# A 31-tap depthwise convolution as banded matmuls on quads of tokens, its norm token-major, and a low-rank gate in four column groups

## The chip, the cores and the metric

The kernel runs on eight cores of one Trainium2 chip, every core with its own part of the batch. The time is the device time of the slowest core in microseconds (us), the median over runs. TensorE is called PE, VectorE DVE, ScalarE ACT, GpSimd POOL and SyncE SP, as the profile does.

## The reference

One inference step of two layers. A layer projects x to the inputs of four mixers, concatenates their outputs, applies w_out, and follows with a feed-forward part; both parts end in a residual and a LayerNorm. The two mixers that matter here are the gated linear attention, for its forget gate, and the convolution module:

```python
log_a = jax.nn.log_sigmoid((z_lr @ b_gate_w2 + b_gate_b).astype(jnp.float32)) / GATE_TAU   # z_lr: rank 16
...
c_a, c_g = jnp.split(z_c, 2, axis=-1)
c_full = jnp.concatenate([hist_c.astype(x.dtype), c_a * jax.nn.sigmoid(c_g)], axis=1)
y_c = jax.nn.silu(layer_norm(causal_dwconv(c_full, c_conv_w) + c_conv_b, c_ln_g, c_ln_b))  # 31 taps, 256 channels
...
y = jnp.concatenate([y_a, y_b, y_c, y_d], axis=-1) @ w_out
x = layer_norm(ALPHA * x + y); x = layer_norm(ALPHA * x + jnp.square(relu(x @ w_ff1)) @ w_ff2)
```

## The kernel before

A core has one prompt sequence of 2048 tokens and 16 samples of 8 tokens (128 tokens). The prompt is cut into four super-blocks S of 512 tokens; S = 2 also carries the sample tokens. The work is ordered layer by layer: S0 to S3 of layer 0, then S0 to S3 of layer 1. Each (S, layer) has a mixer stage, `emit_M` (called M0 to M7 in that order), and a stage `emit_F` (F0 to F7) with w_out, LayerNorm, four halves of the feed-forward part, and LayerNorm. Activations are kept feature-major (channels on partitions) in `xbM` and `ymix`.

The order of each engine's instructions is not written by hand. All operations are collected; a list scheduler with modelled costs (`Prog.schedule`) lays them out as one first-in-first-out list per engine. A window number makes M(i+1) share a window with F(i), and an operation given by `P.either` may go to ACT or to DVE, as the scheduler chooses. An operation waits for the last writers and readers of the buffer keys that it names. All of them are issued through one helper, so that the profile gives the same line (36) for nearly every instruction; the text below goes by buffer names.

Weights of layer 0 are loaded by POOL, whose DMA converts f32 to bf16, into `mring` (two slots, `mr0` and `mr1`) and `fring` (three slots, with `lng1` as a fourth at the start); SP stores each converted slice to `wc` in DRAM, from where later super-blocks reload it. Four PSUM banks serve M, four serve F.

In `mixer_c` the convolution of a prompt tile is, for each half of 128 channels, 31 matmuls: the stationary operand is a diagonal 128x128 matrix of one tap (`diagC`), the moving operand 512 tokens of the gated input `gCb`, shifted by the tap. Bias, square and bf16 copy follow on ACT or DVE; sums over the 256 channels are four ones-matmuls; then Ln and Exp for the inverse root, four DVE passes and two Silu.

The gate multiplies x by 16 columns of the projection (eight matmuls 128x16 by 512 tokens, into `zlr`), then by `gw2` (16x128, f32). `gw2` is loaded by one SP DMA at the first super-block of each layer. After it stand Exp, Ln, a scan, two Exp and the scaled queries and keys.

Of the kernel before, what the change touches and what calls it, by code (L numbers as in the profile page):

```python
# [8 lines left out]
F32 = mybir.dt.float32  # L9
# [8 lines left out]
NCV = 77  # L18
# [10 lines left out]
WCOLS = 4224  # L29
LEAD = {"sp": 45000.0, "pool": 60000.0}  # L30
# [352 lines left out]
def build_program():  # L383
    nc = bass.Bass("TRN2", target_bir_lowering=False)
# [20 lines left out]
    gw2_d = din("gw2", [2, 16, 128])  # L405
    dln_d = din("dln", [2, 2, 256])
# [30 lines left out]
    with st:  # L437
# [14 lines left out]
        mring = [mk("mr%d" % i, WCOLS, BF16) for i in range(2)]  # L452
# [4 lines left out]
        diagC = mk("diagC", 62 * 128, BF16)  # L457
# [16 lines left out]
        stC = mk("stC", 2 * 2 * 30, BF16)  # L474
# [148 lines left out]
        P.dve(I("memset", stC.c(0, 120), 0.0), (), stC.k(), 120)  # L623
# [25 lines left out]
        def emit_M(S, l):  # L649
# [70 lines left out]
            if S == 0:  # L720
                cload(gw2, DAP(gw2_d, l * 16 * 128, [[128, 16], [1, 128]]), parts=16)
# [250 lines left out]
            def mixer_c():  # L972

                w4, nco4, _ = w_load("M", S, l, 3)
                if S == 0:
                    for j in range(2):
                        for (k0, k1) in ((0, 8), (8, 16), (16, 24), (24, 31)):
                            P.dve(I("tensor_tensor", diagC.ap((j * 31 + k0) * 128, [[128, k1 - k0], [1, 128]]),
                                    ident32.ap(0, [[0, k1 - k0], [1, 128]]),
                                    cvec.ap(l * NCV + 9 + j * 31 + k0, [[1, k1 - k0], [0, 128]]), ALU.mult),  # L980
                                  ident32.k() + cvec.k(), diagC.k((j * 31 + k0) * 128, (j * 31 + k1) * 128), (k1 - k0) * 128)
                LC = 30 + nP + (16 * 38 if has_s else 0)
                first = S == 0 and l == 0
# [7 lines left out]
                cb16 = ar.carve(2 * 512, BF16)
                csq = ar.carve(2 * 512, BF16)
                ar2 = Arena(0, hbuf, "hbuf") if first else ar
                mean = ar2.carve(512, F32)
                msq = ar2.carve(512, F32)
                rstd = ar2.carve(512, F32)
                if first:
                    sgt2 = [ar2.carve(512, F32) for _ in range(2)]
                for j in range(2):
                    P.dve(I("tensor_copy", gCb.c(j * LC, 30), stC.c((l * 2 + j) * 30, 30)), stC.k(), gCb.k(j * LC, j * LC + 30), 30)  # L1000
                if has_s:
                    stc_st = cv32
                    P.dma("sp", stc_st.ap(0, [[256, 4], [1, 256]], parts=120), DAP(stc_d, l * 480 * 256, [[256, 120], [120 * 256, 4], [1, 256]]),
                          [], stc_st.k(), dkey="stc", nbytes=480 * 1024)
                    for grp in range(4):
                        for j in range(2):
                            pb = mbank()
                            P.pe([tr(pb.c(0, 120), stc_st.ap(grp * 256 + j * 128, [[1, 128]], parts=120), ident32.ap(0, [[1, 120]], parts=120), 120, True)],
                                 stc_st.k(grp * 256, grp * 256 + 256) + ident32.k(), pb.k())
                            evac(gCb.ap(j * LC + 30 + nP + grp * 4 * 38, [[38, 4], [1, 30]]), pb.ap(0, [[30, 4], [1, 30]]), pb.k(),  # L1010
                                 gCb.k(j * LC + 30 + nP, j * LC + 30 + nP + 16 * 38), 120)
# [3 lines left out]
                for (t0, n, kind) in TT:  # L1015
# [17 lines left out]
                    for j in range(2):  # L1033
# [5 lines left out]
                        P.dve(I("scalar_tensor_tensor", cview(gCb, j, LC, 30, t0, n, kind, shift=30), tview(sgt, 0, n, kind), 1.0,  # L1039
                                tview(ca32, j * NT + t0, n, kind), ALU.add, ALU.mult), sgt.k() + kca, kcv(gCb, j, LC, 30, t0, n, kind, 30, 30), n)  # L1040
# [3 lines left out]
                        if kind == "s":  # L1044
                            P.dve(I("scalar_tensor_tensor", cst.c(j * 158 + 30, 128), sgt.c(0, 128), 1.0, ca32.c(j * NT + t0, 128), ALU.add, ALU.mult),
                                  sgt.k() + kca, cst.k(), 128)
                if not last:
                    for j in range(2):
                        P.dve(I("tensor_copy", stC.c((l * 2 + j) * 30, 30), gCb.c(j * LC + nP, 30)),
                              gCb.k(j * LC + nP, j * LC + nP + 30), stC.k(), 30)  # L1050
                for (t0, n, kind) in TT:
                    for j in range(2):
                        pb = mbank()
                        P.pe([mm(tview(pb.f, 0, n, kind), diagC.c((j * 31 + k) * 128, 128), cview(gCb, j, LC, 30, t0, n, kind, shift=k),
                                 n, k == 0, k == 30) for k in range(31)],
                             diagC.k(j * 31 * 128, (j + 1) * 31 * 128) + kcv(gCb, j, LC, 30, t0, n, kind, 0, 30), pb.k())
                        P.either(I("activation", cv32.c(j * 512, n), pb.c(0, n), AF.Identity, bias=cv(71 + j), scale=1.0),
                                 I("tensor_scalar", cv32.c(j * 512, n), pb.c(0, n), cv(71 + j), None, ALU.add),
                                 pb.k() + cvec.k(), cv32.k(j * 512, j * 512 + n), n)
# [6 lines left out]
                    p1 = mbank()
                    P.pe([mm(p1.c(0, n), onesb.c(0, 128), cb16.c(j * 512, n), n, j == 0, j == 1) for j in range(2)],
                         onesb.k() + cb16.k(), p1.k())
                    p2 = mbank()
                    P.pe([mm(p2.c(0, n), onesb.c(0, 128), csq.c(j * 512, n), n, j == 0, j == 1) for j in range(2)],  # L1070
                         onesb.k() + csq.k(), p2.k())
                    inv = 1.0 / 256.0
                    P.either(I("activation", mean.c(0, n), p1.c(0, n), AF.Copy, scale=inv),
                             I("tensor_scalar", mean.c(0, n), p1.c(0, n), inv, None, ALU.mult), p1.k(), mean.k(), n)
# [347 lines left out]
```

How the kernel before makes its waits and increments, by code:

```python
            def body(eng):  # L307
                waited = {}
                for op in prog.ops[ename]:
                    need = {}
                    for d in op.edges:
                        if d.dkey is not None:
                            s = prog.dsem[d.dkey]
                            v = 16 * d.didx
                            k = ("d", d.dkey)
                        else:
                            s = prog.esem[d.eng]
                            v = d.cnt
                            k = ("e", d.eng)
                        if need.get(k, (None, 0))[1] < v:
                            need[k] = (s, v)
                    for k, (s, v) in need.items():
                        if waited.get(k, 0) >= v:
                            continue
                        eng.wait_ge(s, v)
                        waited[k] = v
                    for f in op.fns:
                        ins = f(eng)
                    if op.dkey is not None:
                        ins.then_inc(prog.dsem[op.dkey], 16)
                    elif op.signal:
                        ins.then_inc(prog.esem[ename], 1)
                if ename == "sp":
                    for k, lst in prog.dkeys.items():
                        v = 16 * len(lst)
                        if waited.get(("d", k), 0) < v:
                            eng.wait_ge(prog.dsem[k], v)
```

## Time and profile before

| what | value |
|---|---|
| median of the runs | 1847.22 us (3 runs, 1836.33 to 1866.7) |
| span of the profiled execution, slowest core | 1829.2 us (cores 1805.4 to 1829.2) |
| PE busy | 1639.9 us, 9496 matmuls |
| DVE, ACT, POOL busy | 869.9, 772.8, 128.6 us |

The profile holds one execution. Its own time outside the span is not given, so that the span stands beside the median of the other runs. Busy shares are averages over stages with different limits; the rows by stage below are cut at the first w_out matmul of each F.

### The profile page before, as it was taken

The numbers are of one execution on the slowest core, as the hardware profiler recorded it, in microseconds if no ns is written. First come the engines' busy times: TensorE is split into PE (matmuls) and PEld (weight loads), VectorE is DVE, ScalarE is ACT, GpSimd is POOL, SyncE is SP. The second block draws the span as 40 slices with busy tenths as digits, with TensorE's granted clock in tenths as the row PEclk, the third lists the DMA queues.
The fourth block names the chain that finished last, engine by engine and source line by source line (L and its number), as shares of the span: only waits on it lengthen the run. The fifth ranks groups of instructions, "written<-read, shape, count | busy, mean of one in ns | idle before, by whom it ended". The sixth has DMA issues, their size and how long they took to land.

```text
span 1829.2 us, 28411 instructions; the slowest of 8 cores (1805.4 to 1829.2 us)
## 1 busy us (share of the span) xinstructions
PE 1639.9 (90%) x9496; PEld 869.8 (48%) x9654; DVE 869.9 (48%) x1925; ACT 772.8 (42%) x1426; POOL 128.6 (7%) x151
## 2 busy tenths in 40 slices
PE   5699977959899789999899989999999989997996
PEld 2345433436454354554544454456545555453542
DVE  4546304385336633457423573257554763249224
ACT  3253344444255433455434552455425563244423
POOL 1101100010001000000100000000000000001000
PEclk9899988989899899999999999999999999999998
DMA  9999996756989646798599943545444523335342
GB/s 185 214 200 193 189 236 142 214 173 133 164 224 203 195 76 157 174 194 242 115 193 238 209 176 133 189 162 178 136 130 168 196 89 100 124 116 172 128 138 92
DMA packets 107342, 305.96 MB, mean 167 GB/s; under 512 B 15760, under 2 KB 68016, under 8 KB 82992
## 3 DMA queue, kind: packets, MB, share of 16 engines
q1 hardware_dynamic: 58752, 252.31, 42.6%
q0 software_dynamic: 48448, 51.84, 23.1%
q8 instruction: 79, 1.29, 0.3%
q14 instruction: 63, 0.52, 0.1%
HBM read 307.76 MB, written 76.48 MB: 210 GB/s over the span
## 4 chain that ended last, share of the span: by engine, by line
PE 73%; DMA 15%; DVE 4%; issue 4%; ACT 2%; POOL 1%; DVEq 0%; POOLq 0%; SPq 0%; ACTq 0%
PE pst L36 73%; DMA s_fr<-w_ff 4%; DMA s_fr<-wc 4%; DVE s_acc L36 1%; DVE scr L36 1%; DMA wc<-s_mr 1%; DMA wc<-s_fr 1%; DMA s_mr<-w_in 1%; DMA scr<-stc 1%; DMA s_mr<-wc 1%; DMA xb<-s_castb 1%; POOL scr L36 1%; DMA yp<-s_acc 1%; ACT scr L36 0%; DVE s_fst L36 0%
## 5 line engine op out<-in xcount | busy, mean ns | idle before, releaser
L36 PE MATMUL pst<-s_xbF,s_fr 128*128 128x512 bf16 (+2 forms) x3033 | 503.2, 322 | 35.8 <-DMA s_fr<-w_ff 10.9
L36 PE MATMUL pst<-s_fr,s_hbuf 128*128 128x512 bf16 x2054 | 469.0, 382 | 18.0 <-DMA s_fr<-w_ff 6.5
L36 PEld LDWEIGHTS pst<-s_xbF,s_fr 128*128 128x128 bf16 x3072 | 282.2, 100 | 231.1 <-issue 46.6
L36 DVE SCALAR_TENSOR_TENSOR s_acc<-s_acc,pst 128x512 f32<-128x512 f32 x340 | 233.1, 686 | 296.1 <-PE pst L36 292.7
L36 PEld LDWEIGHTS pst<-s_fr,s_hbuf 128*128 128x128 bf16 x2112 | 204.8, 98 | 261.6 <-issue 30.1
L36 ACT ACTIVATE s_sring<-pst 128x512 f32<-128x512 f32 (+2 forms) x303 | 152.4, 505 | 341.6 <-PE pst L36 337.2
L36 PE MATMUL pst<-s_xbM,s_mr 128*128 128x512 bf16 (+3 forms) x1248 | 250.7, 349 | 5.7 <-ACT s_xbM L36 1.6
L36 ACT ACTIVATE scr<-pst 128x512 f32<-128x512 f32 (+10 forms) x228 | 114.9, 514 | 208.1 <-PE pst L36 199.4
L36 DVE SCALAR_TENSOR_TENSOR s_acc<-s_acc,s_fst,s_lng 128x1024 f32<-128x1024 f32 x136 | 173.2, 1280 | 10.7 <-POOL s_fst L36 9.7
L36 ACT ACTIVATE s_hbuf<-s_sring 128x512 bf16<-128x512 f32 (+2 forms) x305 | 159.7, 526 | 36.7 <-DVE s_sring L36 9.9
L36 PEld LDWEIGHTS pst<-s_xbM,s_mr 128*128 128x128 bf16 (+1 forms) x1280 | 114.0, 98 | 123.5 <-issue 15.3
L36 PE MATMUL pst<-s_fr,s_ymix 128*128 128x512 bf16 x502 | 122.3, 390 | 13.9 <-ACT pst L36 5.7
L36 ACT ACTIVATE pst<-s_acc 128x512 f32<-128x512 f32 x136 | 81.3, 598 | 107.7 <-DVE s_acc L36 102.7
L36 PE MATMUL pst<-scr,s_diagC 128*128 128x512 bf16 (+1 forms) x609 | 117.6, 348 | 0.6
L36 ACT ACT_TABLE_LOAD x53 | 68.0, 1283 | 61.3 <-PE pst L36 26.3
L36 PEld LDWEIGHTS pst<-s_fr,s_ymix 128*128 128x128 bf16 x512 | 49.9, 100 | 75.0 <-issue 23.5
L36 PEld LDWEIGHTS pst<-scr,s_diagC 128*128 128x128 bf16 x620 | 56.6, 97 | 59.9 <-issue 0.4
L36 POOL TENSOR_TENSOR s_fst<-s_fst,s_cNH 128x1 f32<-128x1 f32 x68 | 43.9, 645 | 577.9 <-DVE s_fst L36 577.9
L36 DVE TENSOR_SCALAR s_sring<-pst 128x128 f32<-128x128 f32 (+2 forms) x81 | 30.9, 384 | 95.0 <-PE pst L36 79.8
L36 POOL TENSOR_TENSOR scr<-scr,s_cNH 128x8 f32<-128x8 f32 (+2 forms) x25 | 38.6, 1544 | 531.5 <-DVE scr L36 531.5
L36 DVE TENSOR_TENSOR scr<-pst,scr 32x128 f32<-32x128 f32 (+4 forms) x120 | 49.7, 415 | 51.1 <-POOL scr L36 25.7
L36 PE MATMUL pst<-s_mr,s_xbM 128*128 128x256 bf16 x512 | 66.4, 278 | 6.0 <-DMA s_mr<-w_in 5.5
(128 smaller groups left out, 1075.6 us busy)
## 6 DMA issues: line engine op xcount, KB each, us to landing
s_fr<-wc SPq DMA_DIRECT2D x126, 1024.0 KB, 6.1
s_mr<-wc SPq DMA_DIRECT2D x28, 1024.0 KB, 8.2
wc<-s_fr SPq DMA_DIRECT2D x18, 1024.0 KB, 11.8
wc<-w_ff POOLq DMA_DIRECT2D x16, 1024.0 KB, 25.3
s_fr<-w_ff POOLq DMA_DIRECT2D x14, 1024.0 KB, 27.1
x<-s_acc SPq DMA_DIRECT2D x17, 512.0 KB, 11.6
s_acc<-x SPq DMA_DIRECT2D x17, 512.0 KB, 6.2
s_acc<-xp SPq DMA_DIRECT2D x16, 512.0 KB, 10.8
```

Of the source, the lines that this page charges most:

```text
L36: return lambda e: getattr(e, name)(*a, **k)
```

## The change

The convolution is laid out differently. The 512 tokens of a tile are split into 128 quads of four tokens. For a group of 32 channels, the buffer `qb` holds on partition 32 q + ch the tokens 4 i + q (i over the quads). One matmul then takes as stationary operand the 128 partitions (4 phases x 32 channels) by 128 quads, shifted by d quads, and as moving operand a banded 128x128 matrix `convW` that maps four input phases to four output phases. Nine such shifts cover 31 taps; eight channel groups make 72 matmuls of 128 columns. The output has quads on partitions and (channel group, output phase, channel) along the free axis. Bias and LayerNorm are now done there with bn_stats and bn_aggr, a POOL power, and passes with the gain and offset along the free axis (`cln`); one Silu of 1024 elements, eight PE transposes and one copy bring the result back to `ymix`. Filling `qb` takes 32 copies of 32 partitions x 128 elements per tile (eight groups, four phases). `convW` is built once per layer by eight DVE products from `e32` and `wq`. The samples do the same with 32 quads.

The gate's eight matmuls are placed in four column groups of 32 columns, two rounds each; the second matmul has 128 partitions in place of 16. `gw2` is zeroed on 128 partitions by DVE and loaded by four DMAs, to partitions 0, 32, 64 and 96. `mring` slots are 16 columns longer, and a memset by DVE fills these. The scratch for POOL's DMA descriptors is 8192 bytes in place of the default.

```diff
-    nc = bass.Bass("TRN2", target_bir_lowering=False)
+    nc = bass.Bass("TRN2", target_bir_lowering=False, dynamic_dma_scratch_size=8192)
...
+        P.dve(I("memset", gw2.c(0, 128), 0.0), (), gw2.k(), 128)
+        for b_ in mring:
+            P.dve(I("memset", b_.c(WCOLS, 16), 0.0), (), b_.k(WCOLS, WCOLS + 16), 16)
...
-                cload(gw2, DAP(gw2_d, l * 16 * 128, [[128, 16], [1, 128]]), parts=16)
+                for g in range(4):
+                    P.dma("sp", gw2.c(0, 128, parts=16, p0=32 * g), DAP(gw2_d, l * 16 * 128, [[128, 16], [1, 128]]), [], gw2.k(),
+                          dkey=("gw2", g))
...
-                mm_fm(w0, nco0, 512, 16, t0, n, pb, k20)
+                P.pe([mm(pb.c(0, n, parts=32, p0=32 * g), w0.ap((g * 2 + h) * nco0 + 512, [[1, 32]]),
+                         xbM.c((g * 2 + h) * XS + t0, n), n // 4, h == 0, h == 1) for h in range(2) for g in range(4)],
...
-                P.pe([mm(pb.c(0, n), gw2.c(0, 128, parts=16), zlr.c(t0, n, parts=16), n, True, True, True)],
+                P.pe([mm(pb.c(0, n), gw2.c(0, 128), zlr.c(t0, n), n, True, True, True)],
...
-                        P.dve(I("scalar_tensor_tensor", cview(gCb, j, LC, 30, t0, n, kind, shift=30), tview(sgt, 0, n, kind), 1.0,
-                                tview(ca32, j * NT + t0, n, kind), ALU.add, ALU.mult), sgt.k() + kca, kcv(gCb, j, LC, 30, t0, n, kind, 30, 30), n)
+                        m = n // 4
+                        P.dve(I("scalar_tensor_tensor", gq[j].ap(0, [[m, 4], [1, m]]), sgt.ap(0, [[1, 4], [4, m]]), 1.0,
+                                ca32.ap(j * NT + t0, [[1, 4], [4, m]]), ALU.add, ALU.mult), sgt.k() + kca, gq[j].k(), n)
...
+                        for g2 in range(4):
+                            for q in range(4):
...
+                                dst = qp(4 * j + g2, 8, m, q, kind)
+                                P.either(I("activation", dst, src, AF.Copy), I("tensor_copy", dst, src), gq[j].k(),
+                                         kq(4 * j + g2, kind), m, 0.3)
...
-                        P.pe([mm(tview(pb.f, 0, n, kind), diagC.c((j * 31 + k) * 128, 128), cview(gCb, j, LC, 30, t0, n, kind, shift=k),
-                                 n, k == 0, k == 30) for k in range(31)],
...
+                        P.pe([mm(pb.c(gi * 128, 128, parts=m), qp(4 * hb + gi, d, m, 0, kind, 128),
+                                 convW.c(((4 * hb + gi) * NTAP + d) * 128, 128), 128, d == 0, d == NTAP - 1)
+                              for gi in range(4) for d in range(NTAP)],
...
+                        P.dve(I("tensor_tensor", cv.ap(hb * 128, [[32, 4], [256, 4], [1, 32]], m), pb.ap(0, [[128, 4], [32, 4], [1, 32]], m),
+                                cln.ap(hb * 128, [[32, 4], [0, 4], [1, 32]], m), ALU.add), pb.k() + cln.k(), cv.k(), 512)
+                    for q in range(4):
+                        P.dve(I("bn_stats", bst.c(q * 6, 6, m), cv.c(q * 256, 256, m)), cv.k(q * 256, q * 256 + 256), bst.k(), 256)
+                        P.dve(I("bn_aggr", mv.c(q * 2, 2, m), bst.c(q * 6, 6, m)), bst.k(), mv.k(), 50)
+                    P.dve(I("tensor_scalar", rs.c(4, 4, m), mv.ap(1, [[2, 4]], m), 1.0, EPS, ALU.mult, ALU.add), mv.k(), rs.k(), 4)
+                    P.pool(I("tensor_tensor", rs.c(0, 4, m), rs.c(4, 4, m), cNH.c(0, 4, m), ALU.pow), rs.k() + cNH.k(), rs.k(), 4)
+                    for q in range(4):
...
+                        P.dve(I("scalar_tensor_tensor", v_, v_, mv.c(q * 2, 1, m), cln.c(256, 256, m), ALU.subtract, ALU.mult),
...
+                        P.dve(I("scalar_tensor_tensor", v_, v_, rs.c(q, 1, m), cln.c(512, 256, m), ALU.mult, ALU.add),
...
+                    P.act(I("activation", yb.c(0, 1024, m), cv.c(0, 1024, m), AF.Silu), cv.k(), yb.k(), 1024, AF.Silu)
+                    P.pe([tr(pb.b.c((j * 4 + q) * m, m), yb.c(q * 256 + j * 128, 128, m), identb.c(0, m, m), m)
+                          for j in range(2) for q in range(4)], yb.k() + identb.k(), pb.k())
```

The scheduler sees other costs and keys, and so the engines' lists move. On SP, at the start of the program, the stores of converted weights into `wc` stood in this order before, with the one load of `gw2` ahead of all the constants (`dwst` goes into `lng1`, which is used as staging there):

```order
L36 DMA s_gw2<-gw2 16x128
...
L36 DMA s_dbias<-dbt 128x4x128
L36 DMA wc<-s_mr0 128x4224
L36 DMA s_mr0<-wc 128x4224
L36 DMA wc<-s_mr1 128x4096
L36 DMA wc<-s_fr0 128x4096
L36 DMA wc<-s_fr1 128x4096
L36 DMA s_lng0<-lnv 128x2048
```

On SP at the same place in the changed program:

```order
L38 DMA s_gw2<-gw2 16x128
...
L38 DMA s_cln<-cln 128x768
L38 DMA s_lng0<-lnv 128x2048
L38 DMA wc<-s_fr0 128x4096
L38 DMA s_gw2<-gw2 16x128
L38 DMA wc<-s_mr0 128x4224
L38 DMA s_gw2<-gw2 16x128
L38 DMA wc<-s_mr1 128x4096
L38 DMA s_gw2<-gw2 16x128
L38 DMA wc<-s_fr1 128x4096
```

Three of the four loads of `gw2` now stand between stores, the load of `lnv` stands ahead of them, and `fr0` is stored first.

On PE at the start of M0 the gate's second matmul (`gw2`) stood before the projections on `mr1` and `fr0`:

```order
L36 MATMUL pst<-s_xbM0,s_mr0 16x512 x8
L36 MATMUL pst<-s_mr0,s_xbM0 128x256 x8
L36 MATMUL pst<-scr,s_gw2 128x512
L36 MATMUL pst<-s_xbM0,s_mr0 128x512 x8
L36 MATMUL pst<-s_mr0,s_xbM0 128x256 x8
L36 MATMUL pst<-s_xbM0,s_mr0 128x512 x8
L36 MATMUL pst<-s_xbM0,s_mr1 128x512 x32
L36 MATMUL pst<-s_xbM0,s_fr0 128x512 x32
L36 MATMUL pst<-scr,s_diagA 128x512 x3
L36 MATMUL pst<-s_identb,scr 128x128 x4
```

On PE at the same place in the changed program:

```order
L38 MATMUL pst<-s_xbM0,s_mr0 32x512 x8
...
L38 MATMUL pst<-s_xbM0,s_mr1 128x512 x24
L38 MATMUL pst<-s_xbM0,s_fr0 128x512 x16
L38 MATMUL pst<-scr,s_diagA 128x512 x3
L38 MATMUL pst<-scr,s_gw2 128x512
L38 MATMUL pst<-scr,s_diagA 128x512 x3
L38 MATMUL pst<-s_xbM0,s_mr0 128x512 x8
L38 MATMUL pst<-s_xbM0,s_mr1 128x512 x8
L38 MATMUL pst<-s_xbM0,s_fr0 128x512 x16
L38 MATMUL pst<-s_identb,scr 128x128 x4
```

The matmul on `gw2` moved behind 40 of the projections' matmuls, and 35 others stand between it and the transposes of the keys (`s_identb,scr`).

On PE in the window of F4 (layer 1, with M5) the two halves of the convolution stood between feed-forward matmuls (`s_fr`), and the ones-matmuls behind them:

```order
L36 MATMUL pst<-s_fr0,s_hbuf 128x512 x8
L36 MATMUL pst<-scr,s_diagC 128x512 x31
L36 MATMUL pst<-s_fr0,s_hbuf 128x512 x24
...
L36 MATMUL pst<-scr,s_diagC 128x512 x31
L36 MATMUL pst<-s_xbF,s_fr2 128x512 x16
L36 MATMUL pst<-scr,s_onesb 128x512 x4
```

On PE in the same window of the changed program:

```order
L38 MATMUL pst<-s_convW,scr 128x128 x36
L38 MATMUL pst<-s_xbF,s_fr2 128x512 x16
L38 MATMUL pst<-s_convW,scr 128x128 x36
L38 MATMUL pst<-s_fr0,s_hbuf 128x512 x32
L38 MATMUL pst<-s_fr1,s_hbuf 128x512 x8
L38 MATMUL pst<-s_mr0,s_xbM1 128x256 x8
L38 MATMUL pst<-s_fr1,s_hbuf 128x512 x8
L38 MATMUL pst<-s_identb,scr 128x128 x8
```

The halves still have feed-forward work between and behind them; the ones-matmuls are gone, and the transposes of the result stand 56 matmuls behind the second half.

## Rows read from the trace of the kernel before

**Rows 1.** Page, part 1: busy time, share of the span, instructions.

```profile
span 1829.2 us, 28411 instructions; the slowest of 8 cores (1805.4 to 1829.2 us)
...
PE 1639.9 (90%) x9496; PEld 869.8 (48%) x9654; DVE 869.9 (48%) x1925; ACT 772.8 (42%) x1426; POOL 128.6 (7%) x151
```

**Rows 2.** Busy time by stage: stretch, length, engines' busy us, PEclk, DMA share, GB/s.

```profile
0.00:119.00 119.00, 77.17 (x442) 40.56 (x450) 51.47 (x108) 42.78 (x60) 14.97 (x20) 0.93 1.05 200
119.00:366.00 247.00, 218.62 (x1224) 113.08 (x1244) 95.06 (x212) 99.44 (x172) 20.84 (x24) 0.95 0.89 195
366.00:581.00 215.00, 187.57 (x1095) 101.82 (x1111) 113.40 (x268) 94.11 (x179) 20.76 (x22) 0.93 0.79 178
581.00:825.00 244.00, 223.94 (x1373) 121.66 (x1392) 121.05 (x261) 103.64 (x205) 16.59 (x20) 0.96 0.71 161
825.00:1035.00 210.00, 192.40 (x1032) 97.91 (x1049) 94.59 (x200) 93.73 (x164) 18.01 (x19) 0.97 0.84 196
1035.00:1233.00 198.00, 189.19 (x1055) 97.70 (x1071) 96.56 (x208) 87.66 (x153) 8.82 (x11) 0.99 0.52 173
...
1439.00:1662.00 223.00, 214.93 (x1323) 117.39 (x1344) 110.78 (x250) 94.66 (x189) 9.81 (x13) 0.98 0.36 124
```

**Rows 3.** Chain of waits in F0: start us, us, what.

```profile
192.91 36.20 DMA s_fr<-w_ff
...
244.36 43.48 DMA s_fr<-w_ff
```

**Rows 4.** Timelines of M0 (60 to 145) and F0: start, us, engine, instruction [idle before].

```profile
65.36 0.69 DVE L36 TENSOR_TENSOR scr<-pst,scr 128x512 bf16<-128x512 f32 x1 [6.42 <-POOL scr L36]
...
88.06 0.41 PE L36 MATMUL pst<-s_wsT,s_xbF 128*64 128x128 bf16 x8 [0.38 <-DVE s_xbF L36]
...
92.19 13.57 PE L36 MATMUL pst<-scr,s_diagC 128*128 128x512 bf16 x61
...
107.62 0.90 PE L36 MATMUL pst<-scr,s_onesb 128*128 128x512 bf16 x3 [0.33 <-ACT scr L36]
...
113.24 1.89 PE L36 MATMUL pst<-s_xbM,s_mr 128*16 128x512 bf16 x8
...
236.26 6.87 PE L36 MATMUL pst<-scr,s_diagC 128*128 128x512 bf16 x30
```

**Rows 5.** Costliest groups by form, PE: busy us, mean ns of one.

```profile
L36 PEld LDWEIGHTS pst<-scr,s_diagC 128*128 128x128 bf16 x620 | 56.6, 97 | 59.9 <-issue 0.4
...
L36 PE MATMUL pst<-scr,s_diagC 128*128 128x128 bf16 x124 | 8.8, 230 | 0.0
```

**Rows 6.** Groups by form, the other engines.

```profile
L36 DVE TENSOR_TENSOR scr<-pst,scr 32x128 f32<-32x128 f32 x64 | 18.3, 286 | 5.7 <-DVE scr L36 1.0
...
L36 ACT ACTIVATE s_hbuf<-s_sring 128x128 bf16<-128x128 f32 x36 | 11.0, 308 | 4.7 <-DVE s_sring L36 1.5 <-DVE scr L36 1.3
```

**Rows 7.** PE's waits from 1035 to 1662 us: us, times, longest.

```profile
PE pst L36 <- DVE scr L36: 8.5, 6, 4.7
```

**Rows 8.** Timeline of M0 from 0 to 65 us.

```profile
3.49 0.50 SPq L36 DMA_DIRECT2D s_gw<-gw  x1
...
20.66 1.69 SPq L36 DMA_DIRECT2D wc<-s_mr  x1
...
27.61 1.12 PE L36 MATMUL pst<-scr,s_gw 16*128 16x512 f32 x2
...
39.14 0.68 DVE L36 SCALAR_TENSOR_TENSOR scr<-pst,scr 128x512 bf16<-128x512 f32 x1
...
52.27 0.39 PE L36 MATMUL pst<-s_identb,scr 128*128 128x128 bf16 x4
```

**Rows 9.** DMA issues, 0 to 70, then 740 to 800: KB, us to landing.

```profile
wc<-s_mr SPq DMA_DIRECT2D x1, 1056.0 KB, 20.8
...
s_gw<-gw SPq DMA_DIRECT2D x1, 8.0 KB, 11.1
...
s_gw<-gw SPq DMA_DIRECT2D x1, 8.0 KB, 14.1
```

More of the change, by code:

```diff
@@ L451, in build_program @@
         fring = [mk("fr%d" % i, 4096, BF16) for i in range(3)]
-        mring = [mk("mr%d" % i, WCOLS, BF16) for i in range(2)]
+        mring = [mk("mr%d" % i, WCOLS + 16, BF16) for i in range(2)]
         lngs = [mk("lng%d" % i, 2048, F32) for i in range(2)]
@@ L983, in mixer_c @@
+                LG = LQ + (160 if has_s else 0)
                 first = S == 0 and l == 0
                 ar = Arena(14 * 1024 if first else 0)
+                ar2 = Arena(0, hbuf, "hbuf") if first else ar
                 ca32 = ar.carve(2 * NT, F32)
-                gCb = ar.carve(2 * LC, BF16)
+                qb = ar.carve(8 * LG, BF16)
                 cst = ar.carve(2 * 158, F32)
-                if not first:
-                    sgt2 = [ar.carve(512, F32) for _ in range(2)]
-                cv32 = ar.carve(2 * 512, F32)
@@ L991, in mixer_c @@
[L991 to L1000, printed above, removed]
@@ L1001, in mixer_c @@
-                if has_s:
[L1002 to L1011, printed above, removed]
+                sgt_ = ar.carve(1024, F32)
@@ new lines, in mixer_c, with qp @@
+                sgt2 = [sgt_.sub(512 * j, 512) for j in range(2)]
+                gq = [ar2.carve(512, BF16) for _ in range(2)]
+                cv = ar2.carve(1024, F32)
+                yb = ar2.carve(1024, BF16)
+                bst = ar2.carve(4 * 6, F32)
+                mv = ar2.carve(4 * 2, F32)
+                rs = ar2.carve(4 * 2, F32)
+                def qp(g, base, n, q, kind, parts=32):
+                    if kind == "p":
+                        return qb.ap(g * LG + base, [[1, n]], parts, 32 * q)
+                    return qb.ap(g * LG + LQ + 16 * base, [[1, n]], parts, 32 * q)
@@ L1053, in mixer_c @@
+                    for hb in range(2):
                         pb = mbank()
-                        P.pe([mm(tview(pb.f, 0, n, kind), diagC.c((j * 31 + k) * 128, 128), cview(gCb, j, LC, 30, t0, n, kind, shift=k),
-                                 n, k == 0, k == 30) for k in range(31)],
[L1056 to L1059, printed above, removed]
@@ L1066, in mixer_c @@
[L1066 to L1074, printed above, removed]
@@ L1353, in _cvec, with _wq @@
     return out
+def _wq(inp):
+    cw = np.asarray(inp["c_conv_w"], np.float32)
+    out = np.zeros((2, 4, 32, 8, NTAP, 4), np.float32)
+    for d in range(NTAP):
+        for q in range(4):
+            for q2 in range(4):
+                k = 4 * d + q - q2 - 2
+                if 0 <= k < 31:
+                    out[:, q, :, :, d, q2] = cw[:, k].reshape(2, 8, 32).transpose(0, 2, 1)
+    return np.ascontiguousarray(out.reshape(2, 128, 8 * NTAP * 4))
 def _dbt(inp):
```

102 lines of the change are left out of this document (61 added, 41 removed).

## The prediction

> **What bounds the kernel now.** I read the busy times first [rows 1]: TensorE works 1639.9 of 1829.2 us, twice any other engine. That share is an average, so next came the busy times by stage [rows 2], cut at the first w_out matmul of every F. M(i+1) runs inside window i+1 beside F(i), so the stages that hold a convolution are M0 (alone, 0 to 119 us) and the windows of F0 to F6. In F4 and F6 (the last two rows; F5 between them is no different) PE is busy 189.19 of 198 and 214.93 of 223 us, and the DMA engines 0.52 and 0.36: PE is the bound. In F1 and F2 PE has 87 and 92%, the DMA 0.79 and 0.71: mostly PE. In F0 and F3 the DMA engines stand at 0.89 and 0.84. F0 waits for weights: its chain of waits runs 36.20 us and again 43.48 us through a load of a feed-forward slice, with 15.2 us between them [rows 3]. M0 keeps PE busy for 77.17 of 119 us; its timeline shows a chain of small steps and of first loads.
>
> **The convolution on PE.** Before, a prompt tile takes 62 matmuls of 512 columns: 13.57 us in one run [rows 4]. After, it takes 72 of 128 columns, each with weights of its own. The nearest row is the old sample convolution, also 128 columns with fresh 128x128 weights: 8.8 us for 124, or 0.071 us each [rows 5]. So 72 x 0.071 = 5.1 us, 8.5 us less. The four ones-matmuls go: three took 0.90 us, four 1.2 at that pace, less what overlaps, so 1.0. The gate's eight full matmuls of 1.89 us become two rounds of four column groups. The nearest row for column groups is the spatial gating's eight with 64 columns, 0.41 us, about 0.05 each where one alone needs more; two rounds at the full row's 0.24 give 0.5 to 0.6, a gain of 1.3 (bounds: 0, if groups run one after another, and 1.65, if all eight take one step). Eight transposes are added, of 128 columns too, 8 x 0.071 = 0.6 us. Sum per prompt tile: 8.5 + 1.0 + 1.3 - 0.6 = 10.2 us less. The samples' convolution goes from 62 to 72 matmuls of the same 0.071, +0.7 us, which the gate of that tile about gives back.
>
> **Beside PE.** The new norm replaces two bias passes, squares, copies, Ln, Exp and their ACT table loads. It adds per tile two 512-element adds, four bn_stats and bn_aggr, a POOL power, eight 256-element passes and one Silu of 1024: about as many operations as go. What is really new are 32 copies of 32 x 128; similar small operations take 0.308 us on ACT and 0.286 on DVE [rows 6], so 32 x 0.3 = 9.6 us per tile. The order puts 25 of them on ACT in most tiles. In a window ACT works about 94 of 210 us and DVE about 100 [rows 2], and PE waits for DVE only 8.5 us in all of 1035 to 1662 us [rows 7]; I cost the copies at 0, hidden by that idle time. In M1 to M7 the second half's matmuls and F's own matmuls lie around the chain copies, convolution, norm, transposes. Without that cover a copy on the path costs its 0.3 us (a rival below). A rule of the Trainium skill speaks against this part: "VectorE: DVE Perf Modes", The TRN2 errata, says that small operations between SBUF operands pay a fixed extra per instruction, and asks for tiles of 512 elements or more. It would make the 32 copies cost several times one operation on the same data; it prices engine time, and whether that is late at PE is left to the waits.
>
> **What counts, stage by stage.** F4 to F6: 3 x 10.2 less about 1 for the share that PE idles there, -30. F1 and F2: -8 each, -16, as PE has about 90% and the rest of a gain runs into the next load. F0, bound by its loads: only what PE puts between two loads counts. The chain holds one half of the convolution there, 6.87 us [rows 4], which becomes 2.6, and the gate: -6 (bounds 0 and -10). F3: -5, half a tile, since its DMA share is 0.84 (bounds 0 and -10). M4 reloads the gate weights in four steps, below: +2 (bounds 0 and +10).
>
> **M0 and the gate's weights.** This is where the change can lose. Before, gw2 is one SP DMA issued at 3.49 us that lands after 11.1 [rows 8, 9]. The fp32 gate matmul starts at 27.61. After, four loads write disjoint groups of partitions but one buffer key, so each waits for the one before, and the gate matmul for the fourth. They stand between 1 MB stores into wc, each of which waits for a POOL load. The first such store took 20.8 us to land [rows 9], and a 1 MB load (lnv) now stands ahead of them too. Load 2 is issued behind the store of fr0 at the first weight's landing, 20.66 by the old store's issue. Behind that store it lands near 42 to 49; loads 3 and 4 each go behind one more store. At a third of a store to a whole one each (8 to 20 us), the fourth lands at 58 to 88; I take 66: 46 for the second and about 10 us for each of the other two, since little else is in that queue by then. By the row for the load alone (11.1 us; the one of layer 1 took 14.1 [rows 9]) three in a row from 20.66 end at 54 to 63.
> Queued behind the gate matmul on PE are 35 matmuls of projections and then the transposes of k. Behind the gate's result are Exp, Ln, scan, Exp and the product that ran at 39.14 before, 11.5 us after the gate, and the transposes, which ran at 52.27 [rows 8]. So these now start at 66 + 13 = 79, 27 us later. From the transposes to the convolution at 92.19 were 39.9 us. In them lie 6.42 us in which DVE waits for POOL [rows 4]; POOL has that time in the later schedule, so about 33 remain, and the convolution starts at 112. The stage's rest, 26.8 us to the first w_out matmul at 119, loses 8.5 + 1.0 and gains the transposes, so about 17: 129, or +10. Bounds: -10, if the loads land before 52 and nothing is late, and +27, if nothing is made up. F0's loads start from there, so its end moves by it too. The fr0 load also now goes ahead of mr0 and mr1 (the pads' memset holds these back): the first projections start one load later, but the third load's landing does not move, so 0.
> By the Trainium skill, "DMA: Bandwidth & Descriptors", Anatomy of one DMA, a transfer costs about 2 us plus its bytes over the bandwidth: four 8 KB loads would be done within some 10 us, and M0 would only win. The rows for this very load, 11.1 and 14.1 us, stand against it: in this kernel it queues.
>
> **Sum.** +10 - 6 - 16 - 5 + 2 - 30 = -45 us. The profile gives the span of 1829.2 us and no separate time for that execution; the median of the runs, 1847.22, lies 18.0 above the span, the fastest run 7.1. Span 1829.2 - 45 = 1784, and with the same 18 around it 1802.
>
> **Rivals.**
> 1. *The small loads are quick or the wait is hidden in M0.* For: all stores but one may be drained before; 8 KB is nothing. Against: 11.1 and 14.1 us. M0 and F0 then have 0 to -10 in place of +10: -60 in all, 1787.
> 2. *The weight loads are not hidden.* Each matmul of 128 columns needs a new 128x128 weight; a load takes 0.097 us [rows 5], more than the 0.071 step. If load and matmul add, 0.15 us: 72 x 0.15 = 10.8, a tile gains 4.5 instead of 10.2. Over the five tiles that count in F1 to F6 that is 28 less, in M0 5 less: -12, 1835. Against: the old sample convolution has the same form and ran at 0.071. For: its weights sat at aligned columns, the new ones slide by one bf16 element per tap.
> 3. *Layer 0 keeps its DMA pace and M0 loses all.* +27 in M0, 0 in F0 and F3, -6 in F1 and F2 together, -24 in F4 to F6: about 0, 1846 with M4's +2.
> 4. *The other side: slower by the copies.* ACT and DVE are strict FIFOs; runs of 6 and 16 copies stand in front of F's evacuations. PE has four PSUM banks for F; while ACT does 16 copies, 5 us, PE fills at most four banks of eight matmuls (1.9 us each) and then stands. Price: 8 tiles x 32 x 0.3 = 77 us, if all of it becomes PE idle time. It decides from 45/77, about 60%, on. With M0's +27 (17 more than forecast) it gives +77 - 45 + 17 = +49 at most; I put it at +35, 1882. Against: PE's largest waits are for DVE, 8.5 us in 627 [rows 7], four banks of eight matmuls cover 7.6 us, and the copies can be done by either engine.
>
> **How the numbers follow.** Forecast 0.48; rival 1 0.20; rival 2 0.12; rival 3 0.12; rival 4 0.08. A measurement of this kernel tells about 2% (37 us) from no change. The forecast's own range is 1780 to 1826 (M0 -10 to +27, F0 and F3 between their bounds); it lies under 1810 with about six in ten, 0.29; rival 1 nearly all, 0.18; rival 2 0.03: faster 0.50. Slower over 2%: most of rival 4 and a tail of rival 3, 0.08. The rest, 0.42, is within 2%. Range for 8 in 10: 1768 to 1845.
>
> **What would show it.** Right: the convolution's group on PE near 5 us per prompt tile; M0's gate matmul beginning at 54 to 88 us with a wait for the load of gw2 or its issue, and the first w_out matmul near 129; windows F4 to F6 about 10 us shorter each, still above 93% PE. Wrong: a step over 0.1 us in the convolution (rival 2); a gate matmul near 30 us (rival 1); F0 to F3 unchanged in length (rival 3); PE's waits for ACT or DVE grown by tens of us (rival 4). PE busy should drop by about 80 us in any case but rival 2.

## The result, and the profile after

The changed kernel takes 1820.96 us in the median against 1847.22, ratio 0.9883 [0.9845, 0.9922]: 1.2% or 22 us faster, where 45 were forecast. The medians take in slower executions of both kernels; the ratio, here and below, goes by the fast ones alone (means 1817.6 and 1839.0 us). The time lies in the stated range; the gain is just under half of the forecast's. Run again beside other kernels (e18 below) it stood at 0.9924 [0.9895, 0.9953], a gain of 14 us.

The page of the profile after, its first part, answers to [rows 1]:

```profile
span 1809.8 us, 29478 instructions; the slowest of 8 cores (1768.5 to 1809.8 us)
...
PE 1574.3 (87%) x9794; PEld 858.2 (47%) x9794; DVE 954.9 (53%) x2196; ACT 756.3 (42%) x1480; POOL 140.5 (8%) x161
```

PE lost 65.6 us of busy time, less than the 82 (8 x 10.2) forecast, and the span only 19.4. Busy time by stage, cut at the first w_out matmuls as in [rows 2], with the same columns:

```profile
0.00:161.00 161.00, 70.79 (x437) 39.30 (x438) 57.99 (x135) 41.13 (x64) 16.23 (x21) 0.80 0.84 176
161.00:401.00 240.00, 214.41 (x1288) 113.45 (x1287) 105.61 (x238) 98.59 (x182) 21.87 (x25) 0.94 0.86 184
401.00:620.00 219.00, 179.95 (x1131) 99.35 (x1130) 130.82 (x329) 89.07 (x175) 22.59 (x23) 0.90 0.75 173
620.00:843.00 223.00, 211.32 (x1401) 119.48 (x1400) 120.01 (x283) 102.90 (x210) 17.87 (x21) 0.97 0.70 176
843.00:1040.00 197.00, 183.59 (x1079) 96.78 (x1078) 113.78 (x236) 91.96 (x176) 20.29 (x21) 0.97 0.88 215
1040.00:1225.00 185.00, 179.21 (x1092) 96.41 (x1091) 100.96 (x223) 92.03 (x177) 9.96 (x12) 0.99 0.53 181
1225.00:1426.00 201.00, 193.43 (x1330) 110.63 (x1328) 136.75 (x346) 87.77 (x184) 11.61 (x13) 0.99 0.47 158
1426.00:1641.00 215.00, 206.13 (x1359) 115.78 (x1358) 120.98 (x274) 91.67 (x197) 12.24 (x13) 0.98 0.37 126
```

F5, the row before the last, was in the kernel before:

```profile
1233.00:1439.00 206.00, 201.97 (x1288) 113.10 (x1310) 119.83 (x285) 96.03 (x191) 10.46 (x11) 1.00 0.45 150
```

M0 is 42 us longer (161 for 119), F2 21, F3 and F4 13 each and F6 8 shorter; F1, 215 before, is 219. In M0 the granted clock of PE fell to 0.80. The chain of waits of M0 (start, us, what) shows where its time goes: SP's own issues until the second load of `gw2` at 29.30, then three loads, the last two each released by the one before:

```profile
9.21 8.31 SPq L38
...
19.00 5.73 SPq L38
...
25.25 2.70 SPq L38
28.05 1.16 SPq L38
29.30 28.56 DMA s_gw<-gw
57.93 10.80 DMA s_gw<-gw
68.79 12.30 DMA s_gw<-gw
81.22 2.06 PE pst L38 x2
```

PE's timeline in M0 after, from the gate to the first w_out matmul, answers to [rows 4, 8]:

```profile
81.22 2.05 PE L38 MATMUL pst<-scr,s_gw 128*128 128x512 f32 x2 [15.76 <-DMA s_gw<-gw]
...
98.25 0.39 PE L38 MATMUL pst<-s_identb,scr 128*128 128x128 bf16 x4
...
140.04 5.82 PE L38 MATMUL pst<-s_convW,scr 128*128 128x128 bf16 x72 [6.05 <-DVE scr L38]
...
160.97 3.40 PE L38 MATMUL pst<-s_lng,s_ymix 128*128 128x512 bf16 x8
```

A second wait lies beside the first. DVE's timeline shows the products that build `convW`, with 25.71 us of idle time until `wq` lands, and M0's evacuations queued behind them:

```profile
44.17 10.24 DVE L38 TENSOR_TENSOR s_convW<-s_e,s_wq 128x1152 bf16<-128x1152 f32 x8 [25.71 <-DMA s_wq<-wq]
```

A third stands before the convolution itself. In the whole kernel PE is idle for 11.4 us just before its matmuls, nearly all of it until DVE has made the last copies; before the change that idle time was 0.6 us:

```profile
L36 PE MATMUL pst<-scr,s_diagC 128*128 128x512 bf16 x485 | 108.8, 379 | 0.6
```

```profile
L38 PE MATMUL pst<-s_convW,scr 128*128 128x128 bf16 x576 | 37.6, 229 | 11.4 <-DVE scr L38 10.2 <-ACT scr L38 1.2
```

6.05 us of it lie in M0 (the row at 140.04 above) and 4.13 in F5.

In F1 PE waits for DVE, which it hardly did before (its longest group there was 5.1 us, for ACT). PE's waits from 401 to 620 us:

```profile
PE pst L38 <- DVE scr L38: 24.6, 7, 9.6
PE pst L38 <- DVE s_ymix L38: 6.1, 4, 4.9
```

The two longest of these waits are not for the copies:

```profile
431.59 0.58 PE L38 MATMUL pst<-s_identb,scr 128*128 128x128 bf16 x4 [9.58 <-DVE scr L38]
...
520.99 1.08 PE L38 MATMUL pst<-s_ident,scr 128*128 128x128 f32 x4 [9.12 <-DVE scr L38]
```

Ahead of the first, DVE works through the passes of a LayerNorm on `s_acc`. Ahead of the second, DVE itself stands for 10.79 us until the samples' history (`stc`) lands.

Cores differ, so stages are compared below by the median over the eight cores, from the first w_out matmuls in each core's timeline (us). The columns after and e18 are one kernel, profiled on two occasions: F0 to F3 differ by 15 us together.

| stage | before | after | e18 (after again) | e17 | e16 | e5 |
|---|---|---|---|---|---|---|
| M0 | 118 | 150 | 153 | 135 | 126 | 127 |
| F0 | 244 | 234 | 240 | 238 | 239 | 242 |
| F1 | 212 | 214 | 216 | 215 | 216 | 209 |
| F2 | 244 | 225 | 228 | 230 | 229 | 218 |
| F3 | 209 | 193 | 198 | 202 | 202 | 196 |
| F4 to F6 | 627 | 604 | 607 | 606 | 605 | 605 |
| slowest core's span | 1829 | 1810 | 1823 | 1810 | 1808 | 1784 |

### The profile page after: what moved, and what is told of

Its sections match the earlier page's. It is cut to its first block, busy times and chain, and to the rows that moved or that the text cites. A ratio compares the mean times of both kernels' runs of the same rounds, so it can differ in the third digit from the quotient of the medians.

```text
span 1809.8 us, 29478 instructions; the slowest of 8 cores (1768.5 to 1809.8 us)
## 1 busy us (share of the span) xinstructions
PE 1574.3 (87%) x9794; PEld 858.2 (47%) x9794; DVE 954.9 (53%) x2196; ACT 756.3 (42%) x1480; POOL 140.5 (8%) x161
## 4 chain that ended last, share of the span: by engine, by line
PE 69%; DMA 15%; DVE 6%; issue 4%; ACT 3%; SPq 2%; POOL 1%; DVEq 0%; POOLq 0%; ACTq 0%
PE pst L38 69%; DMA s_fr<-w_ff 4%; DMA s_fr<-wc 3%; DMA s_gw<-gw 3%; DVE scr L38 3%; DMA scr<-stc 2%; DVE s_acc L38 2%; SPq L38 2%; DMA s_mr<-wc 1%; DMA wc<-s_fr 1%; ACT scr L38 1%; POOL scr L38 1%; DMA x<-s_acc 1%; ACT s_xbF L38 1%; DVE s_hbuf L38 0%
## 5 line engine op out<-in xcount | busy, mean ns | idle before, releaser
L38 PE MATMUL pst<-s_fr,s_hbuf 128*128 128x512 bf16 x2112 | 479.4, 383 | 17.8 <-DMA s_fr<-w_ff 9.9
L38 ACT ACTIVATE s_sring<-pst 128x512 f32<-128x512 f32 (+2 forms) x291 | 142.3, 491 | 302.4 <-PE pst L38 300.6
L38 ACT ACTIVATE scr<-pst 128x512 f32<-128x512 f32 (+10 forms) x213 | 111.0, 531 | 304.8 <-PE pst L38 251.2
L38 PEld LDWEIGHTS pst<-s_xbM,s_mr 128*128 128x128 bf16 (+1 forms) x1280 | 110.2, 99 | 154.7 <-issue 53.2
L38 ACT ACTIVATE s_hbuf<-s_sring 128x512 bf16<-128x512 f32 (+2 forms) x287 | 150.5, 526 | 34.2 <-DVE s_sring L38 10.2
L38 ACT ACTIVATE scr<-scr 32x128 bf16<-32x128 bf16 (+4 forms) x210 | 76.5, 366 | 90.2 <-DVE scr L38 77.9
L38 POOL TENSOR_TENSOR scr<-scr,s_cNH 128x8 f32<-128x8 f32 (+3 forms) x34 | 49.3, 1449 | 507.9 <-DVE scr L38 507.9
L38 DVE TENSOR_SCALAR s_sring<-pst 128x128 f32<-128x128 f32 (+2 forms) x93 | 42.6, 462 | 79.2 <-PE pst L38 63.4
L38 DVE TENSOR_TENSOR s_hbuf<-s_sring 128x256 bf16<-128x256 f32 (+2 forms) x97 | 44.5, 460 | 66.2 <-ACT s_sring L38 59.5
## 6 DMA issues: line engine op xcount, KB each, us to landing
wc<-s_fr SPq DMA_DIRECT2D x18, 1024.0 KB, 10.2
```

The lines of the kernel that those rows point to most:

```text
L38: return lambda e: getattr(e, name)(*a, **k)
```

## The experiments

**One gate load.** The four loads become one of 128 partitions, with the zero rows laid out beforehand:

```diff
-                for g in range(4):
-                    P.dma("sp", gw2.c(0, 128, parts=16, p0=32 * g), ... dkey=("gw2", g))
+                cload(gw2, DAP(gw2_d, l * 128 * 128, [[128, 128], [1, 128]]))
```

> The changed kernel with the gate's second weight laid out with its zero rows beforehand and loaded by one DMA at the head of the constants. Theory (the 42 us that M0 grew by are the serial loads, and M0 delays all that follows): the gate matmul starts near 32 us instead of 81.2, the first w_out matmul near 120 instead of 161, and most of that stays to the end: 30 us less than the changed kernel, about 1790, ratio to the kernel before 0.970. Rival (the weight stream of layer 0 sets the end of F3, so that an earlier M0 only waits later): the first w_out matmul near 120 too, but F0 to F3 longer by 30 together, about 1815, ratio 0.985.

Ratio 0.9856 [0.9813, 0.9899]. The gate matmul started at 34.1 us, yet the first w_out matmul at 133, not 120, since DVE's queue now held M0. F0 to F3 were 14 us longer than in the profile above, but no longer than in e18 below.

**One half of the change alone.** The kernel before with the new gate and its four loads; the new convolution with the old gate; and the kernel before with the scratch size only.

> The kernel before with only the gate in four column groups and its four loads. Theory (serial loads cost M0): the gate matmul starts late, at 50 to 80 us depending on where the loads fall between the stores, M0 is 20 to 35 us longer; eight tiles give back 1.3 us each: about 1860, ratio 1.008 (1.000 to 1.015). Rival (the delay is covered): ratio 0.994, the gate's 10 us gained.

0.9901 [0.9865, 0.9938]. The gate matmul was late (53.0) and M0 12 us longer, as the theory has it, but F0 fell from 244 to 226 and took it back: the rival held.

> The changed kernel with the old gate and its one load: only the convolution and its norm are changed. Theory (convolution gains what PE loses where PE is the bound): first w_out matmul near 118, F4 to F6 each about 8 to 10 us shorter than before, about 1797, ratio 0.973. Rival (layer 0's weight stream gives M0's part back): F4 to F6 alone count, about 1820, ratio 0.985.

0.9890 [0.9852, 0.9929], near the rival's number, and not for its reason: the gate matmul ran at 27.9, but the convolution began only at 113.3 and w_out at 135. And F4 to F6 gave 12 us together, half of the theory's 24 to 30: PE's busy time there fell by 21, its idle time rose by 10.

> The kernel before with the smaller scratch for POOL's DMA descriptors only. Theory (the scratch plays no part): ratio 1.000 within 0.4%, F0 within 3 us. Rival (fewer POOL loads under way, so layer 0 is slower): F0 to F3 longer by 10 us or more, ratio 1.006.

0.9999 [0.9961, 1.0037]: the scratch plays no part.

**The first loads.** The pads' memset moves from DVE to POOL ahead of its loads; then also `e32` and `wq` go among the first constants:

```diff
-            P.dve(I("memset", b_.c(WCOLS, 16), 0.0), ...
+            P.pool(I("memset", b_.c(WCOLS, 16), 0.0), ...
...
         cload(ident32, ident_d.ap())
+        cload(e32, e32_d.ap())
+        cload(wq, DAP(wq_d, 0, [[8 * NTAP * 4, 128], [1, 8 * NTAP * 4]]))
```

> As the one-load kernel, and the pads of the mring slots are filled by POOL ahead of its loads instead of DVE, so that mr0 is loaded before fr0 again. Theory (first projections one load earlier, but the third load's landing sets M0): within 5 us of the one-load kernel, about 1788. Rival (the order of the first loads is a cost of its own): 10 us less than the one-load kernel, about 1780.

0.9781 [0.9740, 0.9822]; M0 was no shorter (133). The gain came in F1 and F2 (211 and 220).

> The one-load kernel with POOL's pads, and wq (144 KB) loaded among the first constants, so that DVE need not stand 23 us before the convW products with M0's evacuations queued behind. Theory (DVE's queue behind wq is the second loss in M0): the first w_out matmul at 118 to 122 us instead of 133, PE's wait for DVE in M0 of 34.8 us down to about 14, and 10 us of it kept: ratio to the kernel before 0.972. Rival (layer 0's end is set by the weight stream, whatever M0 does): F0 longer by what M0 is shorter, ratio 0.978 as without this.

0.9712 [0.9653, 0.9772], 1785.51 us: this version beats both kernels. M0 is 127.

**The same loads with the list after M0 unchanged.** The pads' move had also changed PE's list from F0 to F2, so that these two ratios mix M0 with another order. Three kernels on one chip, whose lists on PE differ in M0's first 15 rows alone (SP's also where M4 reloads `gw2`): the changed kernel (e18), with one gate load (e17), and with `wq` early too, the pads left on DVE (e16).

> The changed kernel again, on the same chip as the other two, to compare them with: ratio 0.988, by either theory.

> The one-load kernel again, beside the other two: M0 18 us shorter than in the changed kernel in the median of the cores. Theory: ratio 0.980. Rival: 0.986, as the first time.

> The changed kernel with one gate load and wq early, no other mend: PE's order as in the changed kernel from the end of M0 on. Theory (M0's delay is the miss, and most of it stays to the end): the first w_out matmul at 125 to 130 us, ratio 0.977, 20 us below the changed kernel. Rival (F0 to F3 take the delay back, and the gain of the mended kernel is the other order): ratio 0.985.

0.9924 [0.9895, 0.9953], 0.9860 [0.9827, 0.9892], 0.9814 [0.9773, 0.9855]. M0 is 153, 135 and 126. The whole step, 1.1% or 20 us for 26 us of M0, is clear; how it falls on the gate load and on `wq` is clear in M0 and within the intervals at the end. DVE's timelines of e17 and e16:

```profile
41.38 10.24 DVE L38 TENSOR_TENSOR s_convW<-s_e,s_wq 128x1152 bf16<-128x1152 f32 x8 [21.54 <-DMA s_wq<-wq]
```

```profile
24.24 10.24 DVE L38 TENSOR_TENSOR s_convW<-s_e,s_wq 128x1152 bf16<-128x1152 f32 x8 [4.43 <-DMA s_wq<-wq]
```

So e5's further 1.0% belongs to what came with the pads, mr0 first and the other order from F0 to F2; it shows in F1 and F2. The order is the likelier: e13 below also has POOL's pads and mr0 first, but the lists of e16 after M0, and its F1 and F2 are 215 and 229 us, as in e16. Which of the moved instructions earns it was not tried.

**The serial loads put back** into the e5 kernel, twice, as the first gave no ratio:

> The mended kernel (one gate load, POOL's pads, wq early; ratio 0.9712) with the four serial gate loads put back. Theory (the serial loads hold M0, and an M0 that ends about 30 us later costs a part of that at the end): the gate matmul at 65 to 85 us, the first w_out matmul near 145 to 155, ratio 0.981, 15 to 20 us above the mended kernel. Rival (only wq and the order of the first loads mattered, a late gate is absorbed in F0): ratio 0.973.

> The mended kernel with the four serial gate loads put back, run again for a ratio. Its first profile had the first w_out matmul at 140 to 151 us (mended: 125 to 130) and spans 20 to 30 us longer. Theory (the serial loads cost what M0 grows by, and the end keeps it): ratio 0.984, 20 us above the mended kernel. Rival (the loads cost nothing at the end): 0.973.

0.9848 [0.9815, 0.9881] in the second. M0 143, the chain again through the loads; the list of F0 to F3 went back to the first order with it, so the 25 us above e5 are both. Beside e16, whose lists are the same after M0, e13 is 17 us longer in M0 and about 6 us at the end, with intervals that overlap. Its chain of waits:

```profile
26.31 25.72 DMA s_gw<-gw
52.09 9.93 DMA s_gw<-gw
62.08 15.04 DMA s_gw<-gw
```

No store stands ahead of the first of these loads on SP here, only `lnv` (1 MB) and the constants, and it took 25.72 us all the same.

**The samples' history.** The two stc loads no longer wait for each other (`cv.k()` becomes what they read, with a key for each written); alone, and on top of e5:

> The changed kernel with one thing undone: the two loads of the samples' history (stc) go side by side, where now the 32 KB one waits for the 448 KB one and the DVE copy behind both stops DVE's queue. Theory: PE's wait for DVE in F1 falls from 24.6 us to about 13, F1 from 219 to 208 us, and F5 by 3: about 1808, ratio 0.982. Rival (DVE's other waits take its place): F1 within 3 us of 219, ratio 0.988.

> All four mends together: one gate load, POOL's pads, wq early, stc loads side by side. Theory (the convolution's own gain was right, and four waits hid it): M0 near 120, F1 near 205, F4 to F6 as in the changed kernel: ratio 0.967, about 1783. Rival (weight stream): 0.976.

0.9860 [0.9800, 0.9920], and 0.9714 [0.9665, 0.9764] on top of e5's 0.9712. F1 was 213, for 214 and 216 in the two profiles of the changed kernel. The theory fell: the wait of 9.12 us was gone, but the one of 9.58 stayed, and in F1 of the first PE's wait for DVE was still

```profile
PE pst L38 <- DVE scr L38: 18.0, 9, 9.6
```

**Prices, in the e5 kernel.** Each copy done twice; the convolution's matmuls done twice (the second set overwrites the first); copies for both channel halves merged to 16 of 32 x 256:

> The mended kernel with each of the 32 copies per tile (and those of the samples) done twice, 288 more small operations in all prompt and sample tiles beyond the first set, some 90 us of ACT and DVE time. Theory (the copies lie beside PE's work): F4 to F6 longer by less than 3 us each, M0 by about 5, ratio 0.976. Rival (the copies are on the path): 8 x 32 x 0.3 = 77 us, ratio 1.01.

0.9947 [0.9909, 0.9986]: 43 us above e5, far more than the 9 of the theory. But doubling the copies also put PE's list back near the first order (with like neighbours merged, 23 of some 830 rows in the traces differ from e16's list, 142 from e5's). Beside e16, which differs from it in the pads too, it is 1.3% or 25 us, and that is the better price. The copies' rows, in e5 and after the edit:

```profile
L38 ACT ACTIVATE scr<-scr 32x128 bf16<-32x128 bf16 x143 | 43.9, 307 | 26.0 <-DVE scr L38 16.5 <-ACT scr L38 0.4
...
L38 DVE COPY scr<-scr 32x128 bf16<-32x128 bf16 x81 | 15.1, 186 | 17.0 <-ACT scr L38 12.8 <-DVE scr L38 0.3
```

```profile
L38 ACT ACTIVATE scr<-scr 32x128 bf16<-32x128 bf16 x290 | 89.0, 307 | 37.1 <-DVE scr L38 17.9 <-ACT scr L38 0.8
...
L38 DVE COPY scr<-scr 32x128 bf16<-32x128 bf16 x158 | 29.3, 185 | 27.4 <-ACT scr L38 20.1 <-DVE scr L38 0.5 <-DVE s_hbuf L38 0.2
```

These rows grew by 59 us of engine time together; with the copies of M0 and of the samples, which have rows of their own, it is some 80. Against e16, M0 and F5 grew by 9 and 8, F0 and F1 by 4 and 5; F4 and F6, with no sample tile and few loads, by 2 each, as the theory said.

> The mended kernel with the copies into qb for both halves of the channels merged: 16 copies of 32 x 256 per tile instead of 32 of 32 x 128. Theory (part of the copies' 90 us is exposed, as doubling them cost 43): 128 fewer operations at about 0.2 us of fixed time each are 26 us of ACT and DVE time, half of it at the end: ratio 0.964. Rival (the copies as they stand are hidden, only twice as many are not; and merged copies must wait for both halves): 0.971 or a little more.

0.9819 [0.9787, 0.9851], worse than e5: PE's list went back near the first order (23 merged rows from e16's, 148 from e5's). Beside e16 (0.9814), whose loads are as early, it neither gains nor loses; only F5 is 4 us shorter (197).

> The mended kernel with the 72 convolution matmuls of every tile done twice. Theory (PE's time counts nearly in full where PE is the bound, by part in layer 0): 72 x 0.061 = 4.4 us more per tile on PE; F4 and F6 longer by 4, F5 by 9 (its sample tile too), M0 by 4, F0 to F3 by half: about 30 us, ratio 0.988. Rival (PE's time is covered by other waits, and the convolution's gain was worth little): under 10 us, ratio 0.975.

0.9904 [0.9863, 0.9945], 35 us above e5, 17 above e16. The two shapes on PE, before the edit and after:

```profile
L38 PE MATMUL pst<-s_convW,scr 128*128 128x128 bf16 x576 | 37.2, 228 | 11.8 <-DVE scr L38 10.1 <-ACT scr L38 1.7
...
L38 PE MATMUL pst<-s_convW,scr 128*32 128x128 bf16 x144 | 8.6, 219 | 0.0
```

```profile
L38 PE MATMUL pst<-s_convW,scr 128*128 128x128 bf16 x1152 | 68.6, 222 | 6.5 <-DVE scr L38 6.5
...
L38 PE MATMUL pst<-s_convW,scr 128*32 128x128 bf16 x288 | 16.6, 219 | 0.0
```

PE's convolution grew by 39 us and the time by 35. That would be PE's time counting nearly in full, but the run does not show it: F1, F2 and F3 grew by 7, 19 and 7 against e5, F0 fell by 10, and F4 to F6 grew by 1 together, where the theory put most of it. Its lists are neither e5's nor e16's, and a list alone can be worth 1%. What PE's time is worth stays open between 17 and 35 us for 39.

**The other halves, mended.** The new convolution and old gate with `wq` early; the old convolution and new gate with one load and POOL's pads:

> The kernel with the old gate and the new convolution, and wq loaded early. Theory (two thirds of the mended gain is the convolution's, and DVE's queue behind wq took it): the first w_out matmul at 122 to 128 instead of 135, ratio 0.978. Rival (M0 does not matter here, the gate's columns carry the rest): ratio 0.989 as without the early wq.

0.9877 [0.9819, 0.9935], as without: M0 133, and the rival held. F4 to F6 gave 10 us.

> The kernel before with only the gate changed, its weight loaded by one DMA and the pads filled by POOL: no late gate in M0. Theory (eight tiles by 1.3 us of PE, as the prediction had it): ratio 0.994, no better than the gate with serial loads (0.990) by more than the noise. Rival (the gate's part is larger, as the pair of mended kernels suggests): 0.984.

0.9899 [0.9860, 0.9937]: M0 118 and F0 243, with the late gate of e2 131 and 226, and the same end. That kernel is about 18 us faster, not 10, and in it the late gate was free. F4 to F6 gave 4 of the 18, as 1.3 us a tile asks; F1 and F2 gave 10, and there the gate is not told apart from the moved lists.

## Why the prediction was wrong

**M0, the step that failed.** It was put as "66 + 13 = 79 ... 129, or +10", with bounds -10 to +27. On the profiled core it was +42 (161), in the median +32. By its own terms: the gate matmul ran at 81.2, not 66 (+15), inside the bounds of 58 to 88. Load 2 was issued at 29.30, not 20.66, for SP had stood in its own issues (8.31, 5.73 and 2.70 us in the chain; the first, for `dlng`, was there before too, 9.14) before it reached the store; then it took 28.56, the next 10.80 and 12.30 against 10 each. From gate to transposes it was 17.0, not 13 (+4). From there to the convolution 41.8, not 33 (+9); at its end stands a wait of 6.05 us for DVE's copies, where PE had none. From there to w_out 20.9, not 17 (+4). The mechanism was right, a serial chain of small loads; the size was not, and the upper bound took too little of what follows. e16, with M0 at 126, stands 20 us below e18 on the same chip and with the same lists after M0. That is most of the missing 23, and it is the one step that was taken out by an edit.

That e16's M0 is +8, near the forecast's +10, is chance. Its gate matmul is not late at all, and for that case the prediction had -10. The rest of M0's growth is not the gate's:

```profile
33.43 1.91 PE L38 MATMUL pst<-scr,s_gw 128*128 128x512 f32 x2
...
109.16 5.51 PE L38 MATMUL pst<-s_convW,scr 128*128 128x128 bf16 x72 [6.01 <-DVE scr L38]
```

**The copies, put at 0.** "I cost the copies at 0, hidden by that idle time" left out M0, where no other matmuls cover them, and the stages with a sample tile. PE stood for 11.4 us before the convolution, 6.05 of it in M0 and 4.13 in F5. That is far from the 77 of rival 4, but it is not nothing.

**What was not seen.** The prediction named what stands behind the gate matmul on PE, but not what stands behind the `convW` products on DVE: they wait for `wq`, and M0's evacuations queue there. In the changed kernel the gate hides this; with the gate mended it is M0's bound (135 to 126 us from e17 to e16).

**F1.** Forecast -8, measured +2 (+4 in e18): PE's wait for DVE is 24.6 us. The stc pair holds one of its two long waits, and undoing it gave F1 2 or 3 us at most (e6). The copies are not the reason: PE stands 1.2 us before the convolution there, doubling them made F1 5 us longer (e10 against e16), and merging them did not help. With e5's lists F1 is 209 and that wait 12.6 us. So the order is part of it; the cause within the list stays open.

**F0, F2, F3.** Forecast -6, -8 and -3 with M4's gate loads; measured -10, -19 and -16 (-4, -16 and -11 in e18). These stages gave more than their loads' share suggested. From e18 to e16 M0 lost 26 us and the end 20; F0 to F3 took back about 3 and F7 3. In the gate-only kernel F0 took back all of M0's delay; why there, was not tried.

**F4 to F6.** Forecast -30, measured -23. The price of the work on PE held: 37.6 us for 576 matmuls in the changed kernel is 0.065 each, 4.7 a tile for 5.1, and the gate's two rounds took 0.61 us, as forecast. In the median of the cores PE's busy time in these stages fell by 29 us. The term for PE's idle time did not hold: put at 1, it was 7, most of it in F5, where PE now waits for the copies. F6 kept 8, F4 10, F5, with a sample tile, 4.5. The parts do not add up: the convolution alone gave 12 and 10 here (e3, e12), the gate alone 4 (e15), both 23; why was not tried.

**The slowest core.** The time is that of the slowest core. In the two profiles it stands 18 us above the median core after, for 8 before; over the executions that e18's ratio uses it is 17 for 11. M0 alone spreads from 141 to 161. The prediction had no term for this.

**The sum** in medians: +32 - 10 + 2 - 19 - 16 - 23 = -34. Medians of stages do not add up exactly: the median core's span fell by 30, the slowest core's by 19, and the measured gain is 22. In e18 the same terms give +34 - 4 + 4 - 16 - 11 - 21 = -14, as measured. So M0, F1, F4 to F6 and the slowest core missed one way, and F0, F2 and F3 the other way by 28 us; that the time fell in the range owes something to luck. The range itself, 1780 to 1826, is narrower than its bounds: M0, F0 and F3 at their bounds together give 1773 to 1830.

**The rivals.** Quick small loads (rival 1): no, three of them took 52 us. The Trainium skill's fixed 2 us ("DMA: Bandwidth & Descriptors", Anatomy of one DMA) is given there for transfers that GpSimd issues; for these loads of SP, behind others in their queue, it was far too little. Weight loads not hidden (rival 2): no, 0.065 us. Layer 0 keeping its pace (rival 3): M0's price above its +27, but F2 and F3 gained all the same. Copies (rival 4): no; they cost 11.4 us before the convolution, and doubling them 25 us for 80 of engine time. The Trainium skill's warning on small operations ("VectorE: DVE Perf Modes", The TRN2 errata) was right for engine time: 128 elements took 0.307 us on ACT and 0.186 on DVE, 256 elements (e14) only 0.414 and 0.218.

## What to carry to other kernels

Writers of disjoint parts of one buffer under one key form a chain; at the start of this program, where the queue holds other loads and stores, a link of 8 KB cost 10 to 29 us. A constant that is needed late can still be early on an engine's list: look at every instruction that waits for a new load and at what is queued behind it on that engine, not only at the consumer that comes to mind. When a scheduler writes the lists, compare variants whose lists agree after the edit: here the list that came with another order of the first loads was worth 1%, as much as the mend itself, and the doubled copies looked nearly twice as dear beside the wrong list (43 us for 25).

## What was not expected of the hardware

An SP issue can take long: `dlng` held SP for 8.31 us and `wq` for 5.73 in M0, so that all behind them were late before they were queued. After 6.95 us of idle time eight matmuls of 512 columns took 3.57 us in M0 at the lower of the two clocks (1.2 GHz, granted clock 0.50 in this stretch), against 1.89 a little earlier at the full one (2.4 GHz, granted 1.00):

```profile
35.70 1.89 PE L38 MATMUL pst<-s_xbM,s_mr 128*128 128x512 bf16 x8
...
45.41 3.57 PE L38 MATMUL pst<-s_xbM,s_mr 128*128 128x512 bf16 x8 [6.95 <-DMA s_mr<-w_in]
```
